# Eight-core hybrid attention layer: six blocks' columns loaded ahead of scale and shift, four key blocks multiplied slice by slice, five low parts on GpSimd

**Profiler page.** How to read it: one execution, slowest core, us unless ns; L and a number is a source line. 1 busy time by engine, 2 the same in 40 slices (tenths; PEclk the granted TensorE clock), 3 DMA queues, 4 the chain that set the end, 5 groups by cost and what they waited for, 6 DMA issues and landing times.

```text
span 355.6 us, 5221 instructions; the slowest of 8 cores (348.6 to 355.6 us)
## 1 busy us (share of the span) xinstructions
PE 312.4 (88%) x2022; PEld 264.5 (74%) x2022; DVE 220.9 (62%) x463; ACT 168.5 (47%) x313; POOL 27.4 (8%) x29
## 2 busy tenths in 40 slices
PE   4029997898989999959999989989999999899991
PEld 3029997865746667637799867877899999899791
DVE  1787585647377888862647475666685344655845
ACT  2336225777156672443552765614546435533512
POOL 0000000000000000000000111100000000377121
PEclk9997899699999999989999998999999999999998
DMA  7999919987666497000054270045443676474103
GB/s 178 311 325 334 321 18 273 316 285 276 252 220 231 125 330 321 0 0 2 12 227 133 107 236 0 2 149 167 159 142 109 224 230 249 173 234 165 76 0 118
DMA packets 17276, 62.48 MB, mean 176 GB/s; under 512 B 1970, under 2 KB 2148, under 8 KB 16996
## 3 DMA queue, kind: packets, MB, share of 16 engines
q1 hardware_dynamic: 16692, 60.58, 50.8%
q10 hardware_dynamic: 560, 1.57, 1.6%
HBM read 61.10 MB, written 1.05 MB: 175 GB/s over the span
## 4 chain that ended last, share of the span: by engine, by line
PE 59%; DVE 17%; ACT 9%; DMA 8%; issue 3%; POOL 2%; SPq 1%; DVEq 0%; ACTq 0%; POOLq 0%
PE bank L538 15%; PE bank L540 14%; PE bank L539 14%; PE bank L646 7%; DMA xt_raw<-in_x_cols 5%; DVE w_lo L1141 4%; DMA xr_raw<-in_x_rows 2%; PE bank L575 1%; ACT xt_hi L1470 1%; ACT w_hi L1501 1%; DVE xt_lo L1008 1%; DMA w_raw<-in_w_panels 1%; ACT squares L1477 1%; DVE gate_tiles L964 1%; POOL m_lo L517 1%
## 5 line engine op out<-in xcount | busy, mean ns | idle before, releaser
L1141 DVE TENSOR_TENSOR w_lo<-w_raw,w_hi 128x1024 fp32r<-128x1024 f32 x52 | 62.4, 1231 | 38.0 <-ACT w_hi L1501 37.9
L538 PE MATMUL bank<-h_hi,w_hi 128*128 128x256 f32 (+1 forms) x192 | 57.0, 297 | 4.3 <-DVE w_lo L1141 4.3
L539 PE MATMUL bank<-h_lo,w_hi 128*128 128x256 f32 (+1 forms) x192 | 55.3, 288 | 0.0
L540 PE MATMUL bank<-h_hi,w_lo 128*128 128x256 f32 (+1 forms) x192 | 55.2, 288 | 0.0
L1501 ACT ACTIVATE w_hi<-w_raw 128x1024 fp32r<-128x1024 f32 x52 | 53.0, 1051 | 4.6 <-DMA w_raw<-in_w_panels 4.6
L538 PE MATMUL bank<-wkz_hi,xt_hi 128*128 128x272 f32 x96 | 31.9, 332 | 18.6 <-DVE xt_lo L1008 18.2
L538 PEld LDWEIGHTS bank<-h_hi,w_hi 128*128 128x128 f32 x192 | 37.3, 194 | 5.6 <-issue 5.1
L539 PEld LDWEIGHTS bank<-h_lo,w_hi 128*128 128x128 f32 x192 | 37.4, 195 | 0.3 <-issue 0.2
L540 PEld LDWEIGHTS bank<-h_hi,w_lo 128*128 128x128 f32 x192 | 37.3, 194 | 0.0
L538 PEld LDWEIGHTS bank<-wkz_hi,xt_hi 128*128 128x128 f32 x96 | 21.0, 219 | 20.3 <-DVE xt_lo L1008 16.2
L540 PE MATMUL bank<-wkz_hi,xt_lo 128*128 128x272 f32 x96 | 30.5, 318 | 0.0
(11 more groups left out here) (246 smaller groups left out, 675.6 us busy)
## 6 DMA issues: line engine op xcount, KB each, us to landing
w_raw<-in_w_panels SPq DMA_DIRECT2D x52, 512.0 KB, 5.8
xt_raw<-in_x_cols SPq DMA_DIRECT2D x12, 512.0 KB, 12.0
xr_raw<-in_x_rows SPq DMA_DIRECT2D x12, 512.0 KB, 6.3
gate_tiles<-in_ada_t SPq DMA_DIRECT2D x8, 512.0 KB, 6.9
ada_shift<-in_ada_t SPq DMA_DIRECT2D x3, 1024.0 KB, 12.8
ada_scale<-in_ada_t SPq DMA_DIRECT2D x2, 1024.0 KB, 13.9
xt_raw_more<-in_x_cols SPq DMA_DIRECT2D x4, 512.0 KB, 7.3
h_raw<-in_x_own SPq DMA_DIRECT2D x1, 1280.0 KB, 7.8
```

What stands on the lines that cost most here:

```text
L538: mm(o, a_hi, b_hi, start=start, stop=False)
L539: mm(o, a_hi, b_lo, start=False, stop=False)
L540: return mm(o, a_lo, b_hi, start=False, stop=stop)
L1141: V.tensor_tensor(w_lo[:, r], w_raw[:, r], w_hi[:, r].bitcast(F32), ALU.subtract).then_inc(w_ready, 1)
```

**Timings so far.**

| | us |
|---|---|
| time, median of 3 (lowest to highest) | 356.45 (354.55 to 357.66) |
| profiled execution: span of its slowest core | 355.6 |
| spans of all eight cores in it | 348.6 to 355.6 |
| busy in the span: TensorE, VectorE, ScalarE, GpSimd | 312.4, 220.9, 168.5, 27.4 |

**Reference program.**

```python
h = rms_norm(x, g_norm) * (1.0 + scale[:, None, :]) + shift[:, None, :]
proj = h @ w_in
qa, ka, va, ga, qb, kb, vb, gb, za, zm = split_columns(proj)
ya = swa_sink_attention(qa, ka, va, sinks) * silu(ga)
log_alpha = log_sigmoid(za @ w_alpha + b_alpha) / B_GATE_NORM
ob = gla_chunk_causal(qb, kb, vb, log_alpha)        # state S_c = diag(prod alpha) S_(c-1) + sum_s k_dec_s v_s^T
yb = rms_norm(ob, g_head) * silu(gb)
merged = sigmoid(zm)[..., 0, :] * (ya @ w_br_a) + sigmoid(zm)[..., 1, :] * (yb @ w_br_b)
x = x + gate[:, None, :] * (merged @ w_out)
return rms_norm(x, final_norm_g)
```

**Patch.** The columns of blocks 0 to 5 have buffers of their own (4 and 5 in a part of the row buffers) and are loaded earlier, blocks 0 to 2 ahead of the scale tiles. Blocks 0 to 3 are multiplied together, slice by slice (`first_keys`). The squares of blocks 4 and 5 come from columns as well. The low parts of blocks 2 to 6, and the masks, are computed by GpSimd. The key weights are loaded in two halves, the scale and shift in six pieces, and the order of loads and of work on all engines is changed up to block 9.

```diff
...
 PREFIX = BLOCKS - TB
 OWN = PAIRS - 1
 XT_RING, XR_RING = 4, 8
+TOGETHER = 4
+POOL_LOWS = range(2, 7)
 XR_MORE = 2
 GATE_RING = 4
 KEY_LEAD = 6
...
 LOW_RANK_AT = (0, 32, 64)
 SUMMED_FROM = 3
 LOW_RANK_ROWS = LOW_RANK_AT[2] + RANK + 1
-ADA_TILES = ((0, 1), (2, 3), (4, 5), (6,), (7,))
-TABLES = dict(mod_b=24, norm_g=8, head_g=1, c=KB, ident=P, later=P, upto=P, suffix=P, chunks=2, dist=2 * WIN, valid=BLOCKS)
-TABLES_FIRST = 24 + 8 + 1 + KB + P
+ADA_TILES = ((0, 1), (2, 3), (4,), (5,), (6,), (7,))
+TABLES = dict(mod_b=24, norm_g=8, head_g=1, c=KB, ident=P, valid=BLOCKS, later=P, upto=P, suffix=P, chunks=2, dist=2 * WIN)
+TABLES_FIRST = 24 + 8 + 1 + KB + P + BLOCKS
 PIECES = ((0, 0, 512), (1, 0, 512), (0, 512, 512), (1, 512, 256), (1, 768, 256))
...
 ORDER += [("zm", n) for n in range(16)]
 ORDER += [("br", n) for n in range(16)]
 ORDER += [("out", n) for n in range(len(PIECES))]
-SQUARE_ORDER = [4, 5, *range(PREFIX, BLOCKS), *range(KEY_LEAD, PREFIX)]
+SQUARE_ORDER = [6, 7, *range(PREFIX, BLOCKS), *range(8, PREFIX)]
 RMS_FIRST = 4
-RMS_ORDER = [2, OWN, *range(KEY_LEAD // 2, OWN)]
+COLS_SUMMED = KEY_LEAD
+RMS_ORDER = [2, 3, OWN, *range(4, OWN)]
 BLOCK_ORDER = [*range(PREFIX - 1, -1, -1), *range(BLOCKS - 1, PREFIX - 1, -1)]
 OWN_PARTS = {4: range(0, 3), 5: range(3, 6), 6: range(6, KB)}
 FILL = {name: f for f, name in enumerate(ORDER)}
...
     xt_hi = place("xt_hi", [P, XT_RING - 1, KB, P], F32R)
     scan_rows_at = cursor[0]
     xr_raw = place("xr_raw", [P, XR_RING - XR_MORE, D])
+    xt_raw_early = [place(f"xt_raw_early{i}", [P, D], at=scan_rows_at + 8 * D * i) for i in range(2)]
+    xt_lo_early = [place(f"xt_lo_early{i}", [P, KB, P], F32R, at=scan_rows_at + 8 * D * i) for i in range(2)]
+    xt_hi_early = [place(f"xt_hi_early{i}", [P, KB, P], F32R, at=scan_rows_at + 8 * D * i + 4 * D) for i in range(2)]
+    scan_more_at = cursor[0]
+    xt_raw_more = place("xt_raw_more", [P, D], at=scan_more_at)
+    xt_lo_more = place("xt_lo_more", [P, KB, P], F32R, at=scan_more_at)
+    xt_hi_more = place("xt_hi_more", [P, KB, P], F32R, at=scan_more_at + 4 * D)
     cursor[0] += size_of([P, 2, D])
     scan_keys_at = cursor[0]
     wkz_hi = place("wkz_hi", [P, KB, KZ], F32R)
...
     ada_shift = place("ada_shift", [P, KB, D], at=w_lo_at)
     rows_more_at = w_lo_at + 4 * D
-    scan_more_at = w_hi_at + 16 * D
-    xt_raw_more = place("xt_raw_more", [P, D], at=scan_more_at + 8 * D)
-    xt_lo_more = place("xt_lo_more", [P, KB, P], F32R, at=scan_more_at + 8 * D)
-    xt_hi_more = place("xt_hi_more", [P, KB, P], F32R, at=scan_more_at + 12 * D)
     xr_raw_more = place("xr_raw_more", [P, XR_MORE, D], at=rows_more_at + 8 * D)
     squares = place("squares", [P, D], at=w_hi_at + 20 * D)
     gate_tiles = place("gate_tiles", [P, GATE_RING, D], at=w_hi_at)
...
     scale_loaded = [sem(f"scale_loaded{i}") for i in range(len(ADA_TILES))]
     shift_loaded = [sem(f"shift_loaded{i}") for i in range(len(ADA_TILES))]
     gate_loaded = [sem(f"gate_loaded{i}") for i in range(GATE_RING)]
+    wkz_loaded = [sem(f"wkz_loaded{i}") for i in range(2)]
     xt_loaded = [sem(f"xt_loaded{i}") for i in range(XT_RING)]
+    early_loaded = [sem(f"early_loaded{i}") for i in range(2)]
     xr_loaded = [sem(f"xr_loaded{i}") for i in range(XR_RING)]
     own_loaded = [sem(f"own_loaded{i}") for i in range(TB)]
     w_loaded = [sem(f"w_loaded{i}") for i in range(RING)]
...
         return (kd, kd_odd)[p % 2]
+    def cols_slot(s):
+        return s if s < XT_RING else (s - KEY_LEAD) % XT_RING
+    def cols_buffer(s, ring, more, early):
+        if XT_RING <= s < KEY_LEAD:
+            return early[s - XT_RING][:]
+        r = cols_slot(s)
+        return more[:] if r == XT_RING - 1 else ring[:, r]
     def cols_raw_of(s):
-        return xt_raw_more[:] if s % XT_RING == XT_RING - 1 else xt_raw[:, s % XT_RING, :]
+        return cols_buffer(s, xt_raw, xt_raw_more, xt_raw_early)
     def cols_low_of(s):
-        return xt_lo_more[:] if s % XT_RING == XT_RING - 1 else xt_lo[:, s % XT_RING]
+        return cols_buffer(s, xt_lo, xt_lo_more, xt_lo_early)
     def cols_high_of(s):
-        return xt_hi_more[:] if s % XT_RING == XT_RING - 1 else xt_hi[:, s % XT_RING]
+        return cols_buffer(s, xt_hi, xt_hi_more, xt_hi_early)
+    def cols_landed(s):
+        if XT_RING <= s < KEY_LEAD:
+            return early_loaded[s - XT_RING], 16
+        return xt_loaded[cols_slot(s)], 16 if s < XT_RING else 16 * ((s - KEY_LEAD) // XT_RING + 2)
+    def cols_split(s):
+        if s in POOL_LOWS:
+            return xt_ready_pool, s - POOL_LOWS[0] + 1
+        return xt_ready, s + 1 if s < POOL_LOWS[0] else s + 1 - len(POOL_LOWS)
     def rows_landed(s):
...
                              ).then_inc(loaded[i], 16)
             def cols(s):
-                if s == XT_RING - 1:
-                    sp.wait_ge(scale_summed, KB)
-                elif s >= XT_RING:
-                    sp.wait_ge(acc_full, s - XT_RING + 1)
-                sp.dma_start(cols_raw_of(s), x_cols[s]).then_inc(xt_loaded[s % XT_RING], 16)
+                if XT_RING <= s < KEY_LEAD:
+                    sp.wait_ge(cols_summed, 2 * (s - XT_RING) + 2)
+                elif s >= KEY_LEAD:
+                    sp.wait_ge(acc_full, s - KEY_LEAD + 1 if s < KEY_LEAD + XT_RING else s - XT_RING + 1)
+                sp.dma_start(cols_raw_of(s), x_cols[s]).then_inc(cols_landed(s)[0], 16)
             def rows(s):
-                if s in (4, 5):
-                    sp.wait_ge(cols_summed, RMS_FIRST)
-                elif s == XR_RING - XR_MORE:
+                if s < 4:
+                    sp.wait_ge(acc_full, s // 2 + XT_RING + 1)
+                elif s in (4, 5):
+                    sp.wait_ge(cols_summed, COLS_SUMMED)
+                elif s in (XR_RING - XR_MORE, XR_RING - 1):
                     sp.wait_ge(shift_summed, KB)
                 elif XR_RING <= s < PREFIX:
                     sp.wait_ge(g_done, s - XR_RING + 1)
...
                 sp.dma_start(gate_tiles[:, j % GATE_RING, :], ada_t[16 + j]).then_inc(gate_loaded[j % GATE_RING], 16)
             sp.dma_start(tables[:, :TABLES_FIRST], tables_in[:, :TABLES_FIRST]).then_inc(first_loaded, 16)
+            cols(0)
+            cols(1)
+            cols(2)
+            ada(ada_scale, 1, scale_loaded, 0)
+            sp.dma_start(wkz_raw[:, :KB // 2, :], wkz_in[:, :KB // 2, :]).then_inc(wkz_loaded[0], 16)
+            cols(3)
             ada(ada_scale, 1, scale_loaded, 1)
-            sp.dma_start(wkz_raw[:], wkz_in).then_inc(wkz_loaded, 16)
-            ada(ada_scale, 1, scale_loaded, 2)
-            cols(0)
-            ada(ada_scale, 1, scale_loaded, 3)
-            ada(ada_scale, 1, scale_loaded, 4)
-            cols(1)
+            sp.dma_start(wkz_raw[:, KB // 2:, :], wkz_in[:, KB // 2:, :]).then_inc(wkz_loaded[1], 16)
+            for i in range(2, len(ADA_TILES)):
+                ada(ada_scale, 1, scale_loaded, i)
+            cols(4)
             ada(ada_shift, 0, shift_loaded, 0)
-            cols(2)
+            cols(5)
+            ada(ada_shift, 0, shift_loaded, 1)
             sp.dma_start(sink8, sinks.partition_broadcast(P)).then_inc(consts_loaded, 16)
             for at, n in zip(LOW_RANK_AT, (RANK + 1, RANK, RANK + 1)):
                 sp.dma_start(w_al_raw[at:at + n, :], w_alpha[0:n, :]).then_inc(consts_loaded, 16)
-            sp.dma_start(tables[:, TABLES_FIRST:], tables_in[:, TABLES_FIRST:]).then_inc(consts_loaded, 16)
-            ada(ada_shift, 0, shift_loaded, 1)
-            cols(3)
             ada(ada_shift, 0, shift_loaded, 2)
             ada(ada_shift, 0, shift_loaded, 3)
+            cols(6)
+            sp.dma_start(tables[:, TABLES_FIRST:], tables_in[:, TABLES_FIRST:]).then_inc(consts_loaded, 16)
             ada(ada_shift, 0, shift_loaded, 4)
-            cols(4)
-            cols(5)
+            ada(ada_shift, 0, shift_loaded, 5)
+            cols(7)
+            rows(0)
+            rows(1)
+            rows(6)
+            rows(7)
+            cols(8)
+            rows(2)
+            rows(3)
+            for s in range(PREFIX, BLOCKS):
+                rows(s)
+            cols(9)
             rows(4)
             rows(5)
-            cols(6)
-            rows(0)
-            cols(7)
-            rows(1)
-            for s in (*range(PREFIX, BLOCKS), 2, 3, 6, 7):
-                rows(s)
-            cols(8)
-            cols(9)
             sp.wait_ge(xr_squared, 2 + TB)
             sp.dma_start(h_raw[:], x_own).then_inc(xo_loaded, 16)
             rows(8)
...
         def _(pool):
             T = nc.gpsimd.tensor_tensor
+            def cols_low(s):
+                pool.wait_ge(xt_hi_ready, s + 1)
+                if s < COLS_SUMMED:
+                    pool.wait_ge(cols_squared, s + 1)
+                T(cols_low_of(s).rearrange("p k n -> p (k n)"), cols_raw_of(s),
+                  cols_high_of(s).rearrange("p k n -> p (k n)").bitcast(F32), ALU.subtract).then_inc(xt_ready_pool, 1)
+            def masks():
```

(200 more changed lines are left out.)

**Estimate beforehand.** The prediction took TensorE as the bound almost everywhere behind the start, and loads ahead of the last shift tile as the new limit; 9.5 us at zaT and 2.4 us at block 6, about 12, took 356.45 to 344 us, range 337 to 350.

**After the run.**

| | before | after |
|---|---|---|
| time, median of 4 runs each (lowest to highest), us | 355.83 (354.55 to 357.66) | 365.07 (363.79 to 365.61) |
| spans of the eight cores in the profiled execution, us | 348.6 to 355.6 | 355.9 to 363.6 |
| busy in the span of its slowest core: TensorE, GpSimd, us | 312.4, 27.4 | 325.8, 43.8 |

What follows compares the result with a forecast made beforehand.

Steps and rivals of the forecast that it cites:

- the stage behind, with DMA at 0.76: From 68.7 to 140 us, behind the start: DMA at 0.76 leaves room to follow, so the earlier start should be kept.
- five low parts go to GpSimd beside other work: Five low parts move to GpSimd, by estimate 2.6 us each, 13 us in all, running beside other work.
- the loads end near 45 us and the first zaT comes near 50.3: At the start: about 13.6 MB of loads end near 45 us, then 5 us to zaT, 9.5 us earlier than 59.76.
- the row fetch of blocks 4 and 5 leaves the chain: Ahead of zaT: squares come from columns, so the two-block row fetch, 6.57 us from 51.46 us, leaves the chain.
- block 6 gains 2.4 us: Block 6's products, 4.9 us at a clock of 0.50, run earlier or at full clock and give 2.4 us more.
- The strongest way to the other side: GpSimd's slow low parts and half-clock bursts hold back blocks 4 to 6; two more column sums push it to about 360 us.

**Why the prediction was wrong.**

The forecast was 344 us, from 356.45; it came to 365.07. The main cause of the slowdown is that the change put the squares of the core's own rows late on ScalarE, and with them every load that SyncE issues behind the core's own x: with these squares moved forward again, and nothing else, the changed kernel went from 371.1 to 365.9 us, where the kernel before took 364.9 on that chip. The second cause is the low parts on GpSimd, which block VectorE: with only these put back on VectorE it took 368.1 us, and with both undone 360.9. By the runs that the ratios use the first is worth 6.7 us and the second 3.0 to 3.1.

- **That the stage behind, with DMA at 0.76, has room to follow and should keep the gain.** This step failed worst. It looked at DMA's share and not at what releases the loads. SyncE issues in order, and in the middle of its list it waits for the squares of the core's own rows before it issues the own x. The change put those squares on ScalarE behind the third pair's logarithms, which wait for TensorE; the own x went out at 86.9 us instead of 76.3, row blocks 8 and 9, issued behind it at 87.3 us, kept the chain waiting for 11.99 us from 87.73 on, DMA stood at a share of 0.03 from 72 to 86.9 us, and TensorE waited 5.8 us for rs_row. The third pair's decay weights were about level with before (91.9 against 90.9 us, medians of the cores), the fourth pair's 7.7 us late. With the own squares moved into ScalarE's idle 4 us ahead of those logarithms the wait for rs_row was 0.3 us and the fourth pair's weights came at 106.2 us instead of 112.1.
- **That five low parts go to GpSimd beside other work.** The price was right (2.35 us measured, 2.6 estimated), the word beside was wrong. While GpSimd subtracts, VectorE's instructions with two inputs in SBUF stand still: some 10 us over five instructions (1.75 + 2.2 + 1.7 + 2.15 + 2.0). The Trainium skill has this on the page "SBUF — State Buffer", section "Who interferes with whom": such an instruction and a GpSimd instruction that reads SBUF exclude each other, and the one that comes second is blocked, not slowed. The trace agrees: 1.21 us became 2.97 and 3.43, 0.17 became 1.86, 2.31 and 2.18, and where VectorE had come first GpSimd's 2.35 us became 3.02. VectorE had the scale and shift products, which the key products and kz_row wait for; the prediction saw GpSimd's slow parts only as a way to be late themselves.
- **That the loads end near 45 us and the first zaT comes near 50.3.** (zaT is the transposed gate input, with which the scan starts.) On the slowest core kz_row was read at 60.06 and zaT at 63.1 us. Four terms lay between: VectorE blocked; SyncE's load of block 6's columns, which waits for the first key block (38 us) and held the last two shift tiles behind it; the last shift product behind block 5 and its column sum on TensorE; and TensorE at half clock. It waited 2.4 us for the shift near 45 us and then ran 10.7 us at a granted clock of 0.52, in which block 5 and one column sum took twice their time (3.21 us, the next one 1.68). How much each of the four cost was not told apart, except the first: with the low parts back on VectorE kz_row came at 55.8 us instead of 59.6 (medians of the cores), and at 53.5 with the own squares early as well, still behind the 51.3 us of before, although six blocks were multiplied by then. With the shift tiles loaded first too it came at 51.5 to 53.8 us, with no gain in time shown. So the loads could end near 45 us, as sized, but they weren't the limit.
- **That the row fetch of blocks 4 and 5 leaves the chain.** This held: from kz_row to ScalarE's zaT it is 3.05 us after (60.06 to 63.11) and was 6.6 us before (53.10 to 59.67). It can be why the third pair's weights are nearly level although kz_row is 8 us later.
- **That block 6 gains 2.4 us.** The stretch in which block 6 had run at half clock before, 63.8 to 68.7 us, ran at full clock (1.00 instead of 0.50), but two new stretches at half clock came in its place: 45.7 to 56.4 us, and behind the wait for rs_row.
- **The strongest way to the other side** named the low parts and bursts at half clock that hold the start back, with 360 us. Its first half happened, in another way; it didn't name the late own squares.

What stays open: with both waits undone the kernel is at 0.989 of before, about 4 us, not the 12 us forecast, and by its interval (0.9707 to 1.007) not surely faster at all. The missing 8 us lie ahead of the first zaT, which then comes at 56.6 us, 0.8 us earlier than before (57.4, medians of the cores) and not 9.5. What holds it there wasn't tried apart. From 8 to 52 us TensorE is then busy some 40 of 44 us, against 28 before, so its own work, with two more column sums and the key products of two more blocks ahead of kz_row, is the likely limit; that is argued, not shown. Half clock up to 44 us explains little of it: the mean granted clock there is 0.87, and was 0.89 before.

**What to carry to other kernels.**

When a change reorders one engine, list the waits in the middle of the queue that issues the loads, and ask when each is now released: a queue in order turns one late semaphore into late loads for everything behind it, whatever its bandwidth. Work given to GpSimd isn't beside VectorE if it reads SBUF while VectorE's instructions have two inputs there: here five subtractions cost VectorE some 10 us, more than the 6 us (5 x 1.23) that they take on VectorE itself. Give such work away only where VectorE is idle or off the chain. A wait of TensorE is to be priced with the half clock that can follow it: here 10.7 us at 0.52 behind a wait of 2.4 us.

**What the runs showed of the hardware.**

- VectorE instructions of 0.17 us stood for up to 2.31 us while GpSimd's subtraction ran, and show as busy in the profile, not as waiting; VectorE's busy time rose only from 220.9 to 224.6 us, so the busy share hid it.
- After TensorE had stood idle for most of 43.1 to 45.7 us its granted clock averaged 0.52 over the next 10.7 us, though it was busy throughout; eight outer products of 128x512 took 5.97 us behind the wait of 5.8 us for rs_row, and 3.44 us elsewhere. 0.5 is the lower of the clock's two levels, 1.2 GHz of 2.4.
- One chip ran the unchanged kernel at 364.9 us, another at 355.8 us, 2.6% apart; edits of 5 us can only be compared on the same one.
